# Retention heads: a second set of q and k tiles, the prologue beside the scan, and finalize in two parts

## The chip, the cores and the metric

The kernel runs on all 8 cores of one Trainium2 chip. The cores run the same program on different sequences and exchange nothing. The metric is the device time of the slowest core, in microseconds.

## The reference, cut to what matters

One step of a two-layer diffusion backbone. Layer 0 mixes tokens with gated linear recurrences (HGRN2 and GLA heads), layer 1 with retention in 8 heads of 128 by 128 state. Each layer is bidirectional: one scan per direction, outputs summed. This is layer 1:

```python
def odd_mixer(h, s0, decay_logit, w_in, gn_w, w_out, rope):
    q, k, v, g = jnp.split(h @ w_in, ODD_SPLIT_IDX, axis=-1)
    ...  # heads of 128; k * DK_C ** -0.5
    q, k = apply_grid_rope(q, ...), apply_grid_rope(k, ...)   # latent tokens
    lg = jax.nn.log_sigmoid(decay_logit)       # one decay per head and direction
    o, st = bidir_scan(q, (k, k), v, (lg_f, lg_b), s0)
    o = group_rms_norm(o, gn_w) * jax.nn.silu(g)
    return o @ w_out, st

# S_t = g_t S_{t-1} + k_t v_t^T,  o_t = S_t^T q_t, chunk by chunk, both directions
```

The outputs are the final tokens and the final scan states of the context sequences.

## The kernel before

**Tiling.** A core holds 1536 tokens in six segments of 256, or NB = 12 blocks of 128. The modulated input lies transposed in SBUF as hT (8 tiles of 128 features by 1536 tokens, bf16). Weights of two heads are in SBUF at a time: Wb[0] and Wb[1], where head h uses slot h % 2; columns 0 to 127 are q, then k, then v, then the gate g at 384. o_sb holds 12 blocks of 256 fp32 columns; retention uses only its first 128 columns of each.

**One retention head** consists of these generators, each of which yields after a small step:
- gen_V1(h) (through gen_V and proj_v): for each of the 12 blocks eight 128x128 matmuls into a PSUM bank and a copy by ScalarE to v_sb. 12 steps.
- prologue1(h): two decay ramps, one per direction (VectorE: scale, scan, reciprocal, scale) into EpEm. Then for each third of the tokens ("quad", 512 tokens) the cosine and sine tables are loaded on SP's queue, and for q and then k: a projection of eight 128x512 matmuls (proj_fm), ScalarE's copy xbf, a rotation matmul with Rb, t1 = projection * cos and t2 = rotated * sin and t1 + t2 on VectorE, and two products with the decay ramps, one on VectorE, one on GpSimd, which write the q or k tiles of both directions. 20 steps.
- scan_chain1(h, d), one generator per direction: for each block, method A (score matmul k by q, transposing matmul of k by identity, mask product PT on VectorE, scaled copy ktok by ScalarE), then D of the block before (output matmuls and a copy by ScalarE, or an addition by VectorE at the second visit, to o_sb), then BC (at a segment's start a fresh, loaded or flagged state; the state matmul ktok by v; and rec: S = g S + kv on VectorE, its bf16 copy Sbf on ScalarE; at a segment's end a store of the state on SP). 48 steps.
- finalize(h): square of o_sb, sum over columns, scaling (VectorE), power -0.5 (GpSimd), product into on_bf (VectorE); then per quad the gate projection, SiLU by ScalarE, four transposes of on_bf, and the product of both (VectorE) into ogT.

**Order.** Each engine runs its instructions in the order in which Python emits them. run_interleaved goes round and takes one step of every generator that is alive. So the order is fixed by where steps stand in the rounds, not by costs. FW.op (helper of every instruction) puts in semaphore waits from tokens. Tokens of PSUM banks are exclusive (Tk(..., True)): a reader of such a bank is treated as a writer, so two readers of a bank follow each other. next_pab alternates between two banks, PA and PB, for all projections, V blocks, rotations, gates and transposes. M0 and M1 are the scans' banks, one per direction.

**The loop over heads**, before: round-robin of scan(h, both directions) and gen_V1(h+1); after that, round-robin of finalize(h) and prologue1(h+1). q and k tiles (qk), EpEm and o_sb exist once, xbf, t1 and t2 twice, by turns. The weights of head h+2 are loaded on POOL's queue into head h's slot: q, k, v columns ("early") before the scan, the gate columns ("late") after finalize(h). Before the loop, V of head 0 and then its prologue. After it, out_proj with w_out, whose two halves take the places of the weights.

All matmuls have line 383 in the profile, all tensor_tensor operations 367, all loads 397: these are lines of helpers.

Of the kernel before, what the change touches and what calls it, by code (L numbers as in the profile page):

```python
# [212 lines left out]
def build_program(debug=False):  # L213
# [38 lines left out]
    with ExitStack() as st:  # L252
# [353 lines left out]
        class Blk:  # L606
# [89 lines left out]
            def D(self):  # L696
# [11 lines left out]
                for ci in range(len(self.order)):  # L708
                    r0 = self.order[ci] * self.CH
                    sbi = self.sbf_idx[ci]  # L710
                    ins.append(Sbf_tk[d][sbi])
                    for j, (p0, dk, vc) in enumerate(self.subs):
                        Ob = obk[j][0]
                        mms.append((Ob[r0:r0 + self.CH, 0:128], self.qt[p0:p0 + dk, lo + r0:lo + r0 + self.CH], Sbf[d][sbi][p0:p0 + dk, :], False, True))
                mms_sorted = [m for m in mms if m[3]] + [m for m in mms if not m[3]]
# [132 lines left out]
        try:  # L848
# [81 lines left out]
            def scan_chain(hg, step, d):  # L930
# [5 lines left out]
                for i in range(4):  # L936
# [6 lines left out]
                    else:  # L943
# [6 lines left out]
                    hf_ = lo // NH  # L950
                    blks.append(Blk(b, d, subs, qt_t, kt_t, kd_t, [ptk["qt"][hf_], ptk["kt"][hf_], ptk["kd"][c0], ptk["kd"][c0 + 1]], lo, G_of,
                                    [Gq_tk[d][buf][hf_]], st_dst, s0_src, first, hg % 2))
# [45 lines left out]

            qk = [ar(i * 3 * KB, T, BF16) for i in range(4)]
            qk_tk = [Tk("qk%d" % i) for i in range(4)]  # L1000
# [7 lines left out]
            xbf_tks, t1_tks, t2_tks = [Tk("xbf"), Tk("xbf")], [Tk("t1"), Tk("t1")], [Tk("t2"), Tk("t2")]  # L1008
            EpEm_tk, gam_tk, m128_tk = Tk("EpEm"), Tk("gam"), Tk("m128")
# [3 lines left out]
            arena_tks += qk_tk + xbf_tks + t1_tks + t2_tks + [EpEm_tk, gam_tk, m128_tk, on_tk1, cs_tk]  # L1013
            fw.fence(arena_tks)
# [6 lines left out]

            pcount = [0]

            def prologue1(h):
                slot = h % 2
                W = Wb[slot]
                wtk = W_tk[slot]
                for d in range(2):
                    TS("dve", gam_t, ones128, retd[:, 16 + d * 8 + h:17 + d * 8 + h], None, ALU.mult, None, [gam_tk], [consts_tk, retd_tk])
                    Epd = EpEm[:, d * 128:(d + 1) * 128]  # L1030
                    if d == 0:
                        fw.op("dve", lambda e, Epd=Epd: e.tensor_tensor_scan(out=Epd, data0=gam_t, data1=ones128, initial=1.0, op0=ALU.mult, op1=ALU.min),
                              outs=[EpEm_tk], ins=[gam_tk, consts_tk])
                    else:
                        fw.op("dve", lambda e, Epd=Epd: e.tensor_tensor_scan(out=Epd[:, ::-1], data0=gam_t[:, ::-1], data1=ones128[:, ::-1], initial=1.0,
                                                                             op0=ALU.mult, op1=ALU.min), outs=[EpEm_tk], ins=[gam_tk, consts_tk])
                    fw.op("dve", lambda e, Epd=Epd, d=d: e.reciprocal(out=EpEm[:, 256 + d * 128:256 + (d + 1) * 128], in_=Epd), outs=[EpEm_tk], ins=[EpEm_tk])
                    TS("dve", EpEm[:, 256 + d * 128:256 + (d + 1) * 128], EpEm[:, 256 + d * 128:256 + (d + 1) * 128], KSC, None, ALU.mult, None, [EpEm_tk], [EpEm_tk])
                    yield
                for quad in range(3):  # L1040
                    LOAD("sp", "cs", cs_t[0], cos_d[:, quad * 512:(quad + 1) * 512], [cs_tk])
                    LOAD("sp", "cs", cs_t[1], sin_d[:, quad * 512:(quad + 1) * 512], [cs_tk], fresh=False)
                    for which in range(2):
                        pi_ = pcount[0] % 2
                        pcount[0] += 1
                        xbf_t, t1_t, t2_t = xbf_b[pi_], t1_b[pi_], t2_b[pi_]
                        xbf_tk, t1_tk, t2_tk = xbf_tks[pi_], t1_tks[pi_], t2_tks[pi_]
                        pq, pq_tk = next_pab()
                        proj_fm(W, wtk, 128 * which, 128, quad, pq, pq_tk)
                        fw.op("act", lambda e, pq=pq, xbf_t=xbf_t: e.copy(out=xbf_t, in_=pq[:, 0:512]), outs=[xbf_tk], ins=[pq_tk], cost=0.65)  # L1050
                        pr_, pr_tk = next_pab()
# [15 lines left out]
                        yield  # L1067

            def scan_chain1(h, d):
                blks = []  # L1070
                for i in range(NB):
                    b = i if d == 0 else NB - 1 - i
                    gcol = 127 if d == 0 else 128
                    G_of = (lambda r0, gcol=gcol: EpEm[:, gcol:gcol + 1])
                    st_dst = (lambda seg, d=d, h=h: str_d[seg, d, h])
                    first = o_seen1[h]
                    blks.append(Blk(b, d, subs1, qk[2 * d], qk[2 * d + 1], qk[2 * d + 1], [qk_tk[2 * d], qk_tk[2 * d + 1]], b * 128, G_of, [EpEm_tk],
                                    st_dst, s0r_d[d, h], first, h % 2, ktok_scale=EpEm[:, gcol:gcol + 1], nch=1, maskT=maskT128, mask_tks=[m128_tk]))
                return scan_chain_gen(blks)

            o_seen1 = {h_: set() for h_ in range(8)}
# [24 lines left out]
            out_proj(1, w_out_o_d[0], last=True)  # L1106
        except _Stop:
# [126 lines left out]
```

How the kernel before makes its waits and increments, by code:

```python
            def body(eng):  # L182
                for (waits, fn, incs) in e.recs:
                    for (k, v) in waits:
                        eng.wait_ge(sems[k], v)
                    if fn is None:
                        continue
                    ins = fn(eng)
                    for (k, n) in incs:
                        ins.then_inc(sems[k], n)
```

## Time and profile before

| | us |
|---|---|
| two timed runs | 1780.38 and 1812.11, median 1796.25 |
| the profiled execution's own time | 1778.59 |
| its span (slowest core, core 4) | 1777.0 |
| spans of the eight cores | 1769.8 to 1777.0 |

The cores differ by 7 us, and their mean granted TensorE clocks lie between 0.736 and 0.751 of full speed. Read the profile so: busy time of an engine is the sum of its instructions; the windows give it for a stretch. A timeline lists single instructions (or short runs of equal ones, x2) with start, duration, the engine, the helper's line, the operation and its tiles, and in brackets how long the engine was idle before and what released it. "arena" is the scratch memory in which q, k, t1, t2, EpEm and on_bf lie.

### The profile page before, as it was taken

To read this page: it belongs to the slowest core of one execution; us is meant where nothing else is said; L and a number is where in the kernel's file an instruction comes from. 1 tells how busy PE (TensorE), PEld (TensorE's weight loads), DVE (VectorE), ACT (ScalarE), POOL (GpSimd) and SP (SyncE) were. 2 spreads that over 40 slices of the span, in tenths; PEclk is the share of its full clock that TensorE was granted. 3 is DMA by queue.
4 is the path that set the end of the run, shared out by engine and by line. 5 is a ranking of instruction groups with operands and counts; after the bars stand their busy time and mean duration, and the time that the engine had idled before them with its cause. 6 is when DMAs were issued, how large, how long until landed. Compare 5 with 4: busy or idle time off the path is not lost.

```text
span 1777.0 us, 27138 instructions; the slowest of 8 cores (1769.8 to 1777.0 us)
## 1 busy us (share of the span) xinstructions
PE 1063.7 (60%) x6892; PEld 605.8 (34%) x6892; DVE 1004.2 (57%) x2320; ACT 703.2 (40%) x2224; POOL 205.2 (12%) x259
## 2 busy tenths in 40 slices
PE   0346566556575755575555944666666666676567
PEld 0234334334253343243232423323244242432323
DVE  0266666766757544554455517465665656656648
ACT  0364434435344455444542118334143341423423
POOL 0200000000100000010001020312213122221200
PEclk9998677577687787576657965877868677687679
DMA  9900300300213100001001393213133131311223
GB/s 233 140 4 4 35 14 9 38 7 13 35 16 36 20 4 5 8 8 27 5 10 27 48 117 41 51 37 55 40 56 54 40 51 43 56 35 41 54 50 131
DMA packets 120871, 75.49 MB, mean 42 GB/s; under 512 B 65384, under 2 KB 111236, under 8 KB 120592
## 3 DMA queue, kind: packets, MB, share of 16 engines
q0 software_dynamic: 81168, 33.71, 16.9%
q1 hardware_dynamic: 39552, 40.05, 7.1%
q8 instruction: 61, 1.00, 0.2%
q14 instruction: 90, 0.74, 0.1%
HBM read 90.14 MB, written 17.30 MB: 60 GB/s over the span
## 4 chain that ended last, share of the span: by engine, by line
PE 39%; DVE 22%; issue 14%; ACT 12%; DMA 8%; POOL 2%; SPq 2%; DVEq 1%; ACTq 0%; POOLq 0%
PE PA L383 13%; PE PB L383 10%; PE M L383 8%; DVE arena L367 6%; PE Y L383 4%; ACT arena L364 4%; DVE arena L903 4%; DVE S L376 4%; PE O L383 3%; DMA arena<-ada_w 3%; ACT hT L364 2%; DVE PT L367 2%; DMA arena<-sinT 2%; ACT L364 2%; DMA arena<-ada_b 1%
## 5 line engine op out<-in xcount | busy, mean ns | idle before, releaser
L383 PE MATMUL PA<-hT,W 128*128 128x256 bf16 (+2 forms) x1128 | 258.9, 385 | 72.6 <-DVE arena L367 58.4
L383 PE MATMUL PB<-hT,W 128*128 128x256 bf16 (+2 forms) x984 | 201.2, 361 | 21.2 <-ACT arena L364 11.1
L668 ACT CAST Sbf<-S 128x128 bf16<-128x128 f32 x480 | 130.7, 297 | 175.4 <-DVE S L376 163.7
L383 PEld LDWEIGHTS PA<-hT,W 128*128 128x128 bf16 (+1 forms) x1128 | 124.3, 115 | 174.5 <-issue 124.1
L383 PE MATMUL M<-v_sb,ktok 64*128 64x128 bf16 (+2 forms) x576 | 112.2, 260 | 117.0 <-DVE S L376 47.9
L383 PE MATMUL M<-arena 128*128 128x128 bf16 (+1 forms) x384 | 93.1, 254 | 137.4 <-DVE S L376 100.0
L376 DVE SCALAR_TENSOR_TENSOR S<-S,Gq,M 128x128 f32<-128x128 f32 x288 | 92.2, 344 | 126.8 <-PE M L383 109.0
L383 PEld LDWEIGHTS PB<-hT,W 128*128 128x128 bf16 (+1 forms) x984 | 106.7, 114 | 84.8 <-issue 42.6
L903 DVE RECIPROCAL arena<-arena 128x256 f32<-128x256 f32 x72 | 126.2, 1753 | 7.4
L367 DVE TENSOR_TENSOR arena<-arena 128x256 bf16<-128x256 f32 (+1 forms) x240 | 119.3, 510 | 7.8
L383 PEld LDWEIGHTS M<-v_sb,ktok 64*128 64x128 bf16 (+2 forms) x576 | 50.5, 108 | 179.1 <-issue 171.5
L367 POOL TENSOR_TENSOR arena<-arena 128x512 bf16<-128x512 f32 x48 | 78.2, 1629 | 244.3 <-DVE arena L367 244.3
L364 ACT ACTIVATE arena<-arena 128x64 bf16<-128x64 f32 x312 | 84.7, 343 | 54.6 <-DVE arena L367 52.1
L383 PEld LDWEIGHTS M<-arena 128*128 128x128 bf16 (+1 forms) x384 | 39.6, 103 | 187.9 <-issue 180.9
L376 DVE SCALAR_TENSOR_TENSOR S<-S,arena,M 128x128 f32<-128x128 f32 x192 | 64.1, 347 | 66.2 <-PE M L383 30.4
L364 ACT ACTIVATE ktok<-M,arena 128x128 bf16<-128x128 f32 x192 | 67.5, 366 | 61.7 <-DVE PT L367 43.4
L383 PE MATMUL M<-identb,arena 128*128 128x128 bf16 x336 | 89.8, 282 | 0.0
L383 PE MATMUL PB<-W,hT 128*128 128x128 bf16 (+1 forms) x672 | 67.9, 255 | 34.3 <-ACT arena L364 31.5
L367 DVE TENSOR_TENSOR PT<-M,consts_sb 128x128 bf16<-128x128 f32 x192 | 52.5, 288 | 59.8 <-PE M L383 54.4
L367 DVE TENSOR_TENSOR PT<-M,arena 128x128 bf16<-128x128 f32 x192 | 54.0, 290 | 50.4 <-PE M L383 46.1
L601 POOL MEMSET S<- 128x128 f32 x56 | 12.3, 220 | 606.8 <-DVE S L376 251.8
L383 PE MATMUL O<-v_sb,PT 128*128 128x128 bf16 x192 | 49.1, 281 | 54.3 <-DVE S L376 45.6
(135 smaller groups left out, 1923.0 us busy)
## 6 DMA issues: line engine op xcount, KB each, us to landing
arena<-ada_w POOLq DMA_DIRECT2D x8, 1024.0 KB, 20.6
W<-w_in_odd POOLq DMA_DIRECT2D x32, 256.0 KB, 6.3
x_sb<-x SPq DMA_DIRECT2D x12, 512.0 KB, 19.6
W<-w_in_even POOLq DMA_DIRECT2D x24, 256.0 KB, 8.7
arena<-cosT SPq DMA_DIRECT2D x24, 256.0 KB, 2.7
arena<-sinT SPq DMA_DIRECT2D x24, 256.0 KB, 3.0
st_r<-S SPq DMA_DIRECT2D x96, 64.0 KB, 1.6
y<-x_sb SPq DMA_DIRECT2D x12, 512.0 KB, 2.6
```

The source lines that it names most:

```text
L364: fw.op("act", lambda e: e.activation(out=out, in_=in_, func=func, **kw), outs=outs, ins=ins, cost=ecost("act", out))
L367: fw.op(eng, lambda e: e.tensor_tensor(out=out, in0=in0, in1=in1, op=op), outs=outs, ins=ins, cost=ecost(eng, out))
L376: fw.op("dve", lambda e: e.scalar_tensor_tensor(out=out, in0=in0, scalar=scalar, in1=in1, op0=op0, op1=op1), outs=outs, ins=ins, cost=ecos ...
L383: r = e.matmul(o, lhsT=l, rhs=rh, start=s1, stop=s2)
L601: fw.op("pool", lambda e: e.memset(S32[d][nxt][:, :], 0.0), outs=[S32_tk[d][nxt]])
L668: fw.op("act", lambda e, nbf=nbf, nxt=nxt: e.copy(out=Sbf[d][nbf][:, :], in_=S32[d][nxt][:, :]), outs=[Sbf_tk[d][nbf]], ins=[S32_tk[d][nxt]])
L903: fw.op("dve", lambda e: e.reciprocal(out=Em_t, in_=Em_t), outs=[K_["Em"]], ins=[K_["Em"]], cost=0.8)
```

## The change

The q and k tiles and EpEm get a second set. The first set stays in the arena. In the second, q and k of direction 0 lie as bf16 in the unused columns 128 to 255 of o_sb (12 pieces of 128 columns), q of direction 1 in the arena where the second xbf, t1 and t2 were, k of direction 1 in a new tile qkB3. Head h uses set h % 2. xbf, t1 and t2 are single. A block now gets its own 128-column views of q and k instead of whole tiles and an offset; layer 0's calls are adapted, with the same instructions. finalize takes part="head" (through the product into on_bf), "tail" (the three quads), or "all".

The loop changes: finalize(h-1)'s head part runs alone, then the early loads, then a round-robin of scan(h), gen_V1(h+1), prologue1(h+1) and finalize(h-1)'s tail. The gate columns for head h+1 are loaded after that. Before the loop V and prologue of head 0 run round-robin. After the loop stands the whole of finalize(7), between the loads of the two halves of w_out.

```diff
@@ class Blk, A and D
-  self.kt[p0:p0 + dk, lo:lo + 128], self.qt[p0:p0 + dk, lo:lo + 128]
+  self.kt[p0:p0 + dk, :], self.qt[p0:p0 + dk, :]
...
@@ finalize
-        def finalize(W, wtk, subs_fin, on_bf, on_tks):
+        def finalize(W, wtk, subs_fin, on_bf, on_tks, part="all"):
             for (oc, gcol, ch, gncol) in subs_fin:
+              if part in ("all", "head"):
                 TT("dve", on_bf[:, :, :], o_sb[:, :, oc:oc + 128], o_sb[:, :, oc:oc + 128], ALU.mult, on_tks, o_tk)
...
+              if part in ("all", "tail"):
                 for quad in range(3):
                     pg, pg_tk = next_pab()
@@ retention's tiles
-            qk = [ar(i * 3 * KB, T, BF16) for i in range(4)]
-            xbf_b = [ar(12 * KB, 512, BF16), ar(27 * KB + 512, 512, BF16)]
-            t1_b = [ar(13 * KB, 512), ar(28 * KB + 512, 512)]
-            t2_b = [ar(15 * KB, 512), ar(30 * KB + 512, 512)]
-            EpEm = ar(21 * KB, 512)
+            qkB3 = sb("qkB3", [128, T], BF16)
+            o_spare = o_sb[:, :, 128:256].bitcast(BF16)
+            qk_sets = [[QT(ap2=ar(i * 3 * KB, T, BF16)) for i in range(4)],
+                       [QT(ap3=o_spare[:, :, 0:128]), QT(ap3=o_spare[:, :, 128:256]), QT(ap2=ar(27 * KB + 512, T, BF16)), QT(ap2=qkB3[:, :])]]
+            xbf_t = ar(12 * KB, 512, BF16)
+            t1_t = ar(13 * KB, 512)
+            t2_t = ar(15 * KB, 512)
+            EpEm2 = [ar(21 * KB, 512), ar(30 * KB + 512, 512)]
...
@@ prologue1 and scan_chain1
+                EpEm, EpEm_tk = EpEm2[st_], EpEm_tks[st_]
+                qk, qk_tk = qk_sets[st_], qk_tks[st_]
...
-                        pi_ = pcount[0] % 2
-                        pcount[0] += 1
-                        xbf_t, t1_t, t2_t = xbf_b[pi_], t1_b[pi_], t2_b[pi_]
...
-                            dst = qk[2 * d + which][:, quad * 512:(quad + 1) * 512].rearrange("p (c t) -> p c t", t=128)
+                            dst = qk[2 * d + which].quad(quad)
...
@@ the loop over heads
-            run_interleaved([chain([gen_V1(0), prologue1(0)])])
+            def fin1(h, part):
+                return finalize(Wb[h % 2], W_tk[h % 2], [(0, 384, h, 72 + h)], on_bf1, [on_tk1], part)
+
+            run_interleaved([gen_V1(0), prologue1(0)])
             for h in range(8):
                 slot = h % 2
-                W = Wb[slot]
-                wtk = W_tk[slot]
+                if h >= 1:
+                    run_interleaved([fin1(h - 1, "head")])
                 if h + 2 < 8:
                     load_hg_l1(slot, h + 2, "early")
                 gens = [scan_chain1(h, 0), scan_chain1(h, 1)]
                 if h + 1 < 8:
                     gens.append(gen_V1(h + 1))
+                    gens.append(prologue1(h + 1))
+                if h >= 1:
+                    gens.append(fin1(h - 1, "tail"))
                 run_interleaved(gens)
-                gens = [finalize(W, wtk, [(0, 384, h, 72 + h)], on_bf1, [on_tk1])]
-                if h + 1 < 8:
-                    gens.append(prologue1(h + 1))
-                run_interleaved(gens)
-                if h + 2 < 8:
-                    load_hg_l1(slot, h + 2, "late")
-                else:
-                    load_cols(slot, 0, w_out_o_d[0], slot * 512, 512, True)
+                if h >= 1 and h + 1 < 8:
+                    load_hg_l1((h - 1) % 2, h + 1, "late")
                 checkpoint('rh%d' % h)
+            load_cols(0, 0, w_out_o_d[0], 0, 512, True)
+            run_interleaved([fin1(7, "all")])
+            load_cols(1, 0, w_out_o_d[0], 512, 512, True)
             out_proj(1, w_out_o_d[0], last=True)
```

## Rows read from the trace of the kernel before

**Rows 1.** The page: busy us (share of the span) xinstructions of each engine.
```profile
PE 1063.7 (60%) x6892; PEld 605.8 (34%) x6892; DVE 1004.2 (57%) x2320; ACT 703.2 (40%) x2224; POOL 205.2 (12%) x259
```

**Rows 2.** Windows: busy us (xinstructions) of each engine, PE clock, DMA share, GB/s.
```profile
1287.20:1321.90 34.70, 25.94 (x218) 18.51 (x219) 18.37 (x66) 21.34 (x80) 6.06 (x13) 0.60 0.40 53
1321.90:1361.70 39.80, 22.28 (x89) 8.32 (x88) 26.91 (x39) 5.31 (x9) 11.08 (x7) 0.89 0.15 45
```

**Rows 3.** Timeline, DVE: start, us, operation; first of finalize, heads 0 and 6.
```profile
1172.55 1.76 DVE L367 TENSOR_TENSOR arena<-o_sb 128x1536 bf16<-128x1536 f32 x1
...
1619.75 1.76 DVE L367 TENSOR_TENSOR arena<-o_sb 128x1536 bf16<-128x1536 f32 x1
```

**Rows 4.** Timeline, DVE, finalize of head 7, with nothing beside it.
```profile
1688.87 1.76 DVE L367 TENSOR_TENSOR arena<-o_sb 128x1536 bf16<-128x1536 f32 x1
1690.73 1.75 DVE L761 TENSOR_REDUCE stat<-arena 128x12 f32<-128x1536 bf16 x1
1692.60 0.17 DVE L373 TENSOR_SCALAR stat<-stat 128x12 f32<-128x12 f32 x1
1695.33 1.76 DVE L367 TENSOR_TENSOR arena<-o_sb,stat 128x1536 bf16<-128x1536 f32 x1 [2.56 <-POOL stat L367]
```

**Rows 5.** Timeline, PE: first scan matmul of heads 0 and 7, block 2 of 7.
```profile
1140.53 0.27 PE L383 MATMUL M<-arena 128*128 128x128 bf16 x1 [2.54 <-DVE arena L367]
...
1659.19 0.26 PE L383 MATMUL M<-arena 128*128 128x128 bf16 x1 [2.54 <-DVE arena L367]
...
1664.08 0.26 PE L383 MATMUL M<-arena 128*128 128x128 bf16 x1
```

**Rows 6.** Timeline, ACT: a k copy of the scan and its releaser.
```profile
1288.15 0.37 ACT L364 ACTIVATE ktok<-M,arena 128x128 bf16<-128x128 f32 x1 [4.03 <-DVE PT L367]
```

**Rows 7.** Timeline, DVE: mask products and state updates, both directions at once.
```profile
1299.90 0.49 DVE L367 TENSOR_TENSOR PT<-M,arena 128x128 bf16<-128x128 f32 x2 [0.75 <-PE M L383]
...
1301.12 0.61 DVE L376 SCALAR_TENSOR_TENSOR S<-S,arena,M 128x128 f32<-128x128 f32 x2 [0.73 <-ACT v_sb L581]
```

**Rows 8.** Timeline, DVE: a decay ramp's first and last operation, a gate product.
```profile
1328.09 0.28 DVE L371 TENSOR_SCALAR arena<-consts_sb,retd 128x128 f32<-128x128 f32 x1
...
1330.06 0.23 DVE L371 TENSOR_SCALAR arena<-arena 128x128 f32<-128x128 f32 x1
...
1335.43 0.75 DVE L376 SCALAR_TENSOR_TENSOR ogT<-PB,colsA,sg_q 128x512 bf16<-128x512 f32 x1 [0.85 <-ACT sg_q L364]
```

**Rows 9.** Timeline, PE: V block, projection at 1.2 and at 2.4 GHz, rotation.
```profile
1297.77 0.61 PE L383 MATMUL PA<-W,hT 128*128 128x128 bf16 x8
...
1331.07 3.50 PE L383 MATMUL PA<-hT,W 128*128 128x512 bf16 x8 [5.32 <-DVE arena L367]
...
1347.47 1.89 PE L383 MATMUL PA<-hT,W 128*128 128x512 bf16 x8 [0.21 <-DVE arena L367]
...
1350.28 0.38 PE L383 MATMUL PB<-arena,Rb 128*128 128x512 bf16 x1 [0.93 <-ACT arena L1050]
```

**Rows 10.** Timeline, ACT: copy of a projection before its rotation.
```profile
1349.44 0.59 ACT L1050 CAST arena<-PA 128x512 bf16<-128x512 f32 x1 [3.52 <-PE PA L383]
```

**Rows 11.** Timeline, DVE: rotation product, add and decay product, next table's product.
```profile
1350.13 0.69 DVE L367 TENSOR_TENSOR arena<-PA,arena 128x512 f32<-128x512 f32 x1 [0.63 <-ACT arena L1050]
...
1351.56 1.49 DVE L367 TENSOR_TENSOR arena<-arena 128x512 f32<-128x512 f32 x2
...
1355.15 0.69 DVE L367 TENSOR_TENSOR arena<-PA,arena 128x512 f32<-128x512 f32 x1 [2.10 <-DMA arena<-sinT]
```

**Rows 12.** Timeline, POOL: a decay product.
```profile
1352.46 1.72 POOL L367 TENSOR_TENSOR arena<-arena 128x512 bf16<-128x512 f32 x1 [1.83 <-DVE arena L367]
```

**Rows 13.** Timeline, PE: scan blocks 7 and 8 of head 2; DVE: its finalize.
```profile
1309.88 0.26 PE L383 MATMUL M<-arena 128*128 128x128 bf16 x1
...
1312.12 0.26 PE L383 MATMUL M<-arena 128*128 128x128 bf16 x1
...
1321.95 1.76 DVE L367 TENSOR_TENSOR arena<-o_sb 128x1536 bf16<-128x1536 f32 x1
```

More of the change, by code:

```diff
@@ L997, in build_program, with __init__, blk, quad @@
             checkpoint('norm1')
-            qk = [ar(i * 3 * KB, T, BF16) for i in range(4)]
-            qk_tk = [Tk("qk%d" % i) for i in range(4)]
-            xbf_b = [ar(12 * KB, 512, BF16), ar(27 * KB + 512, 512, BF16)]
-            t1_b = [ar(13 * KB, 512), ar(28 * KB + 512, 512)]
-            t2_b = [ar(15 * KB, 512), ar(30 * KB + 512, 512)]
+            class QT:
+                def __init__(self, ap2=None, ap3=None):
+                    self.ap2, self.ap3 = ap2, ap3
+                def blk(self, bb):
+                    return self.ap2[:, bb * 128:(bb + 1) * 128] if self.ap2 is not None else self.ap3[:, bb, :]
+                def quad(self, q):
+                    if self.ap2 is not None:
+                        return self.ap2[:, q * 512:(q + 1) * 512].rearrange("p (c t) -> p c t", t=128)
+                    return self.ap3[:, 4 * q:4 * q + 4, :]
+            qkB3 = sb("qkB3", [128, T], BF16)
+            o_spare = o_sb[:, :, 128:256].bitcast(BF16)
+            qk_sets = [[QT(ap2=ar(i * 3 * KB, T, BF16)) for i in range(4)],
+                       [QT(ap3=o_spare[:, :, 0:128]), QT(ap3=o_spare[:, :, 128:256]), QT(ap2=ar(27 * KB + 512, T, BF16)), QT(ap2=qkB3[:, :])]]
+            qk_tks = [[Tk("qk%d" % i) for i in range(4)], [Tk("qkB%d" % i) for i in range(4)]]
+            xbf_t = ar(12 * KB, 512, BF16)
+            t1_t = ar(13 * KB, 512)
+            t2_t = ar(15 * KB, 512)
             cs_t = [ar(17 * KB + j * 2 * KB, 512) for j in range(2)]
-            EpEm = ar(21 * KB, 512)
+            EpEm2 = [ar(21 * KB, 512), ar(30 * KB + 512, 512)]
             gam_t = ar(23 * KB, 128)
             m128 = ar(23 * KB + 512, 256)
-            xbf_tks, t1_tks, t2_tks = [Tk("xbf"), Tk("xbf")], [Tk("t1"), Tk("t1")], [Tk("t2"), Tk("t2")]
-            EpEm_tk, gam_tk, m128_tk = Tk("EpEm"), Tk("gam"), Tk("m128")
+            xbf_tk, t1_tk, t2_tk = Tk("xbf"), Tk("t1"), Tk("t2")
+            EpEm_tks, gam_tk, m128_tk = [Tk("EpEm0"), Tk("EpEm1")], Tk("gam"), Tk("m128")
             on_bf1 = ar(24 * KB + 512, T, BF16).rearrange("p (b v) -> p b v", v=128)
@@ L1043, in prologue1 @@
                     for which in range(2):
-                        pi_ = pcount[0] % 2
-                        pcount[0] += 1
-                        xbf_t, t1_t, t2_t = xbf_b[pi_], t1_b[pi_], t2_b[pi_]
-                        xbf_tk, t1_tk, t2_tk = xbf_tks[pi_], t1_tks[pi_], t2_tks[pi_]
                         pq, pq_tk = next_pab()
                         proj_fm(W, wtk, 128 * which, 128, quad, pq, pq_tk)
-                        fw.op("act", lambda e, pq=pq, xbf_t=xbf_t: e.copy(out=xbf_t, in_=pq[:, 0:512]), outs=[xbf_tk], ins=[pq_tk], cost=0.65)
+                        fw.op("act", lambda e, pq=pq: e.copy(out=xbf_t, in_=pq[:, 0:512]), outs=[xbf_tk], ins=[pq_tk], cost=0.65)
                         pr_, pr_tk = next_pab()
@@ L1067, in prologue1 @@
                         yield
+            o_seen1 = {h_: set() for h_ in range(8)}
             def scan_chain1(h, d):
+                st_ = h % 2
+                EpEm, EpEm_tk = EpEm2[st_], EpEm_tks[st_]
+                qk, qk_tk = qk_sets[st_], qk_tks[st_]
                 blks = []
@@ L1073, in scan_chain1 @@
                     gcol = 127 if d == 0 else 128
-                    G_of = (lambda r0, gcol=gcol: EpEm[:, gcol:gcol + 1])
+                    G_of = (lambda r0, gcol=gcol, EpEm=EpEm: EpEm[:, gcol:gcol + 1])
                     st_dst = (lambda seg, d=d, h=h: str_d[seg, d, h])
                     first = o_seen1[h]
-                    blks.append(Blk(b, d, subs1, qk[2 * d], qk[2 * d + 1], qk[2 * d + 1], [qk_tk[2 * d], qk_tk[2 * d + 1]], b * 128, G_of, [EpEm_tk],
-                                    st_dst, s0r_d[d, h], first, h % 2, ktok_scale=EpEm[:, gcol:gcol + 1], nch=1, maskT=maskT128, mask_tks=[m128_tk]))
+                    blks.append(Blk(b, d, subs1, qk[2 * d].blk(b), qk[2 * d + 1].blk(b), qk[2 * d + 1].blk(b), [qk_tk[2 * d], qk_tk[2 * d + 1]], b * 128, G_of,
+                                    [EpEm_tk], st_dst, s0r_d[d, h], first, h % 2, ktok_scale=EpEm[:, gcol:gcol + 1], nch=1, maskT=maskT128, mask_tks=[m128_tk]))
                 return scan_chain_gen(blks)
-            o_seen1 = {h_: set() for h_ in range(8)}
             def gen_V1(h):
                 return gen_V(Wb[h % 2], W_tk[h % 2], 256, 128, h % 2)
-            run_interleaved([chain([gen_V1(0), prologue1(0)])])
+            def fin1(h, part):
+                return finalize(Wb[h % 2], W_tk[h % 2], [(0, 384, h, 72 + h)], on_bf1, [on_tk1], part)
+            run_interleaved([gen_V1(0), prologue1(0)])
             for h in range(8):
                 slot = h % 2
-                W = Wb[slot]
-                wtk = W_tk[slot]
+                if h >= 1:
+                    run_interleaved([fin1(h - 1, "head")])
                 if h + 2 < 8:
```

20 lines of the change are left out of this document (10 added, 10 removed).

## The prediction

> **What bounds the kernel now.** I began with the page: TensorE is busy 60% of the span, VectorE 57% [rows 1], so no engine is near its limit, and order and waits decide. The windows then split a retention head. Its scan stretch lasts 34.7 us, with TensorE granted 0.60 of its clock. The stretch with finalize(h) and prologue1(h+1) lasts 39.8 us at 0.89 [rows 2]. Together they are 74.5 us, with 48.2 of TensorE (25.94 + 22.28) and 45.3 of VectorE: each engine leaves over 26 us of a head unused.
>
> Last I followed the timelines in program order, since each engine takes its instructions in that order. I measure heads from finalize's first VectorE operation: 1172.55 for head 0, 1619.75 for head 6 [rows 3], 1688.87 for head 7 [rows 4]. Heads 1 to 6 take (1619.75 - 1172.55) / 6 = 74.53 us each, head 7 takes 69.1, and head 0, from its first scan matmul at 1140.53 [rows 5], 32.0.
>
> **What the change moves.** Beside scan(h) now run gen_V(h+1), prologue1(h+1) and the tail of finalize(h-1); finalize's head part (square, sum, power, scaling) stands alone before the scan. No arithmetic goes away. The interleaver takes one step of every generator per round. A scan has 48 rounds: 3 for block 0, 4 for each of the other 11, 1 for the last output; block k >= 1 has its score matmuls in round 4k. V has 12 rounds, the prologue 20, the tail 6. All that is added sits in rounds 1 to 20, and rounds 21 to 48 keep the scan as it was.
>
> **Rounds 1 and 2 of a full head.** The head part holds VectorE for 8.2 us, 1688.87 to 1697.09, of which 2.56 are a wait for GpSimd's power [rows 4]. Under it TensorE can do block 0's scores, a V block and one gate projection, no more: ScalarE's k copy waits for the mask product on VectorE [rows 6], because PSUM tokens are exclusive, and V's and the gate's copies queue behind it on ScalarE. Then VectorE does both mask products, 0.5 [rows 7], two decay ramps of 2.2 (1328.09 to 1330.29) and the first gate product, 0.75 [rows 8]. That product frees the PSUM bank for the first q projection, which starts at 8.2 + 0.5 + 4.4 + 0.75 + 0.15 = 14.0.
>
> **Rounds 3 to 20.** The prices: a projection 1.9 us at 2.4 GHz, 3.5 at 1.2, a rotation 0.4 [rows 9]; a ScalarE copy 0.6 [rows 10]; the two rotation products 1.3 and add with decay product 1.5 [rows 11]. From a projection's start to its second product's end: 1351.45 - 1347.47 = 4.0. Each line runs from one projection's start to the next:
> - q0 to k0: q0 at 1.2 GHz, after TensorE's wait, 3.5 + copy 0.6 + product 0.7 + 0.2 of handing over = 5.0; gate 1: 1.9 + SiLU 0.7 + transposes 0.7 + gate product 0.8 = 4.1; gate 2 and its SiLU 2.9. 12.0, so k0 starts at 26.0.
> - k0 to q1: 4.0; then on VectorE, in order, gate product 0.8, both state updates 0.6, add 0.7, mask products 0.5; then ScalarE's k and V copies 0.9. 7.5.
> - q1 to k1: 4.0, flag product 0.3, add 0.7, updates 0.6, ScalarE's copies 0.8. 6.4.
> - k1 to q2: no VectorE step lies between: 1.9 + 0.7 + rotation, output and state matmuls 1.1 = 3.7.
> - q2 to k2: its cosine and sine loads stand on SP's queue behind the state stores of the same round 15, and these wait for updates that VectorE reaches 4.0 + 1.5 + 0.6 = 6.1 after k1's start. A table needs 3.7 us from its release (1351.45) to its first product (1355.15) [rows 11]. So the product starts 9.8 after k1's start, 6.1 after q2's. Both products 1.3, mask products and copies 1.1, matmuls 0.2: 8.7.
> - k2 to block 5's scores: 4.0 + 0.4 = 4.4.
>
> From 26.0 that is 30.7: block 5 begins at 56.7.
>
> **What is free here.** xbf, t1 and t2 lose their second buffers. GpSimd's product starts 0.2 after the add and takes 1.7 [rows 12], so t1 is free 2.2 after the add; the next projection's first product is never that near. Were it late by 0.6 each time, 7 heads x 5 would cost 21 us, which the range takes in. The q/k set that lies strided in o_sb has the same tile shapes: 0, with nothing in the trace to price it otherwise. The W loads stand on POOL's queue between the power and memsets that nobody needs before 14 us; the late load of the gate columns has a whole head of slack.
>
> **Rounds 21 to 48.** A block takes 1312.12 - 1309.88 = 2.24, and from block 7's scores to the end are 12.1 [rows 13]; with two more blocks 16.6. The add, decay and mask products still queued in round 20 add 1.2. The head ends at 56.7 + 17.8 = 74.5, against 74.5. **Six full heads give 0**: what the second stretch gives up comes back as longer rounds.
>
> **The edges.** Head 0 has no head part and no tail: q0 starts at about 4.0, after block 0's scores and three V blocks, but its product waits for the ramps; with k0 no longer behind gates, q1 starts at 18.5, not 33.5. 74.5 - 15.0 = 59.5, against 32.0: +27.5, since it has taken in a prologue. Head 7 has head part and gates, but no V or prologue: 8.2, mask products 0.5, gate product 0.75, updates 0.6, gate 1 at 1.2 GHz with its SiLU 4.1, block 1, gate 2 and their products 4.5 put block 2's scores at 18.6; the rest is 1688.87 - 1664.08 = 24.8 [rows 4, 5]. 43.4, against 69.1: -25.7. The prologue before the loop no longer waits for 12 V blocks of 0.5 us [rows 9] but mixes with them, and its table loads still hold it: -1.
>
> **Sum.** +27.5 + 0 - 25.7 - 1 = +0.8 us. The profiled execution took 1778.59 us, its span 1777.0. 1778.59 + 0.8 = 1779.4; I say 1780. That stands at the lower of the two runs shown, 1780.38, not at their median 1796.25.
>
> **The cost that the trace doesn't show** is one round of scan, projection and V together. From below, it is TensorE's own work in the 42.7 us from q0 to block 5: 3.5, seven projections of 1.9, eight rotations and groups of transposes at 0.4, ten V blocks of 0.5, some 5 of scan: 30. From above, it is my chain with every projection at 1.2 GHz. I take the chain with only the first ones slow; it is nearest to rows 6 and 11, where these same handovers are waited for.
>
> **The rivals.**
> - **The waits fill, faster.** The stretch gets half of the way from 42.7 to 30, 6 us per head, in seven heads: 1780 - 42 = 1738. For it speaks that both engines idle 26 us in each head. Against it, that TensorE's and ScalarE's waits are for a particular product [rows 6, 10], behind which more work is now queued. It decides from 5 us a head. 24%. The Trainium skill, Perfetto Trace Analysis, Optimization Strategy, says that regimes whose most-contended engines differ may gain from interleaving; here neither regime comes near filling an engine but VectorE's 26.9 of 39.8 us [rows 2].
> - **The clock does not hold, slower.** Projections now come between scan steps, with waits before them, and run at 1.2 GHz: 1.6 us more each. Six per full head lie on the chain (gate 0 and q0 are slow already, q2 is under its load): 9.6; six heads 58, head 0 about 6: 1780 + 64 = 1844. It decides when four of the six are slow (6 x 6.4 = 38). For it: the scan stretch is granted 0.60 [rows 2], and after 5.32 us without work a projection took 3.50 [rows 9]. Against: the prologue's own waits of about a microsecond did not lower it, 0.89. 18%. The Trainium skill, TensorE: Matmul & The Clock Gate, HAM oscillation, tells of such falls between bursts; by it some of the six would be slow, by the rows of the prologue none.
> - **The chain is right, with one wait per head more or fewer,** up to 3 us a head: +-20. This belongs to the forecast.
>
> **Chances.** Under 2% (36 us; limits 1743 and 1814) a change can't be told from none. The forecast has 58%, all of it within 2%; faster 24%, slower 18%. Its own range is 1760 to 1803. To hold 8 in 10 the range reaches to the faster rival's 1738, and past the upper limit to 1822, about where four of the six projections are slow (38 + 4).
>
> **What would show it.** Finalize's squares 74 to 75 us apart; q0 14 us behind the square; SP waiting for a state update before q2's cosine load; blocks at 2.24 after block 5; head 0 at 59.5, head 7 at 43.4. The forecast is wrong if block 5 comes before 51 us, or if projections after q0 take 3.5.

## The result and the profile after: 1.3% slower

| | us |
|---|---|
| kernel before, six runs | median 1781.01 |
| changed kernel, seven runs | median 1804.81 |
| ratio of the changed kernel to the one before | 1.0131, interval 1.0116 to 1.0146 |
| profiled execution of the changed kernel, and its span | 1802.77 and 1801.2 |

All ratios here leave disturbed executions out, so where a median and a ratio disagree, the ratio counts. The change costs 24 us, where +0.8 was forecast. Its page, against [rows 1]: 7.7 us more of TensorE (slower matmuls, the same number), 16.8 more of VectorE.

```profile
PE 1071.4 (59%) x6892; PEld 605.8 (34%) x6892; DVE 1021.0 (57%) x2320; ACT 699.2 (39%) x2224; POOL 197.0 (11%) x259
```

The timeline of VectorE (start, duration, operation) gives the squares that mark heads, as [rows 3, 4]: heads 0, 6 and 7 of the changed kernel.

```profile
1200.14 1.76 DVE L367 TENSOR_TENSOR arena<-o_sb 128x1536 bf16<-128x1536 f32 x1
...
1670.14 1.76 DVE L367 TENSOR_TENSOR arena<-o_sb 128x1536 bf16<-128x1536 f32 x1
...
1712.55 1.76 DVE L367 TENSOR_TENSOR arena<-o_sb 128x1536 bf16<-128x1536 f32 x1
```

And TensorE's first scan matmul of head 0, as [rows 5]:

```profile
1137.58 0.26 PE L383 MATMUL M<-arena 128*128 128x128 bf16 x1 [3.24 <-DVE arena L367]
```

Between them lies the whole account, with the forecast beside it:

| stretch | before | after | difference | forecast |
|---|---|---|---|---|
| up to head 0's first scan matmul | 1140.53 | 1137.58 | -3.0 | -1 |
| from there to head 0's finalize | 32.0 | 62.6 | +30.5 | +27.5 |
| six full heads | 6 x 74.53 | 6 x 78.33 | +22.8 | 0 |
| head 7 | 69.1 | 42.4 | -26.7 | -25.7 |
| the rest of the span | 88.1 | 88.7 | +0.5 | 0 |
| sum | | | +24.2 | +0.8 |

The loss is in the full heads. Here is TensorE in one of them, whose square starts at 1434.15: the first q projection, gate 1, k0, q1, k1, q2, then block 4's state matmuls, k2 and block 5's scores.

```profile
1448.13 3.57 PE L383 MATMUL PB<-hT,W 128*128 128x512 bf16 x8 [2.02 <-DVE ogT L376]
...
1453.31 3.57 PE L383 MATMUL PB<-hT,W 128*128 128x512 bf16 x8 [0.21 <-DVE arena L367]
...
1461.84 1.89 PE L383 MATMUL PB<-hT,W 128*128 128x512 bf16 x8 [0.28 <-ACT sg_q L364]
...
1469.44 2.57 PE L383 MATMUL PB<-hT,W 128*128 128x512 bf16 x8
...
1476.14 1.89 PE L383 MATMUL PA<-hT,W 128*128 128x512 bf16 x8
...
1479.64 1.89 PE L383 MATMUL PA<-hT,W 128*128 128x512 bf16 x8
...
1488.67 0.52 PE L383 MATMUL M<-v_sb,ktok 128*128 128x128 bf16 x2 [4.53 <-ACT ktok L364]
...
1489.06 3.57 PE L383 MATMUL PA<-hT,W 128*128 128x512 bf16 x8
...
1495.83 0.26 PE L383 MATMUL M<-arena 128*128 128x128 bf16 x1 [1.55 <-DVE S L376]
```

| from the square to | q0 | k0 | q1 | k1 | q2 | k2 | block 5 | end |
|---|---|---|---|---|---|---|---|---|
| forecast | 14.0 | 26.0 | 33.5 | 39.9 | 43.6 | 52.3 | 56.7 | 74.5 |
| measured, this head | 14.0 | 27.7 | 35.3 | 42.0 | 45.5 | 54.9 | 61.7 | 78.9 |
| mean of the six full heads | 14.0 | 27.3 | 35.0 | 41.5 | 45.0 | 54.7 | 61.1 | 78.3 |

The steps of order were right to a few tenths. What is longer is gate 1 at 3.57 us (+1.7 up to k0), the wait for the tables (9.4 from q2 to k2, not 8.7), and k2 at 3.57 with what follows (6.8, not 4.4). On the mean of the six heads these three are +1.3, +1.0 and +2.0 us; block 5 to the end takes 17.2 instead of 17.8, and the rest adds 0.1. k2 takes 3.57 in all six heads, gate 1 3.23 on the mean (3.57 in four, 3.23 and 1.89 in the others), q1 2.43. The windows of the same head (columns as in [rows 2]) show the granted clock at the lower level in the stretches of gate 1 and k2, the second and the fourth, and in the fifth, where little but the scan is left:

```profile
1434.15:1448.10 13.95, 6.17 (x35) 3.48 (x34) 10.49 (x16) 1.73 (x6) 5.29 (x6) 0.62 0.75 105
1448.10:1457.00 8.90, 7.85 (x20) 2.60 (x21) 1.78 (x4) 1.27 (x5) 0.00 (x0) 0.50 0.00 0
1457.00:1489.00 32.00, 20.84 (x163) 12.16 (x161) 18.30 (x35) 11.03 (x38) 5.80 (x6) 0.87 0.14 44
1489.00:1493.00 4.00, 3.62 (x9) 1.02 (x9) 1.87 (x2) 0.89 (x4) 1.71 (x1) 0.50 0.00 0
1493.00:1513.04 20.04, 12.61 (x81) 7.33 (x82) 15.33 (x51) 10.66 (x39) 2.92 (x6) 0.50 0.22 34
```

The tables' wait, on SP's queue and on VectorE: both state stores, the cosine and the sine load, and the first rotation product of the third quad.

```profile
1482.01 0.83 SPq L400 DMA_DIRECT2D st_r<-S  x2
...
1482.93 0.38 SPq L397 DMA_DIRECT2D arena<-cosT  x1
...
1483.37 0.42 SPq L397 DMA_DIRECT2D arena<-sinT  x1
...
1486.58 0.69 DVE L367 TENSOR_TENSOR arena<-PA,arena 128x512 f32<-128x512 f32 x1 [4.38 <-DMA arena<-sinT]
```

SP stands still until the state updates of round 15, as the forecast had it. VectorE then waits 4.38 us for the sine table. TensorE waits 4.53 us for block 4's k copy, and the next projection is a slow one.

### The profile page after: what moved, and what is told of

It reads as the page before. It is cut to its first block, busy times and chain, and to the rows that moved or that the text cites. A ratio compares the mean times of both kernels' runs of the same rounds, so it can differ in the third digit from the quotient of the medians.

```text
span 1801.2 us, 26870 instructions; the slowest of 8 cores (1793.7 to 1801.2 us)
## 1 busy us (share of the span) xinstructions
PE 1071.4 (59%) x6892; PEld 605.8 (34%) x6892; DVE 1021.0 (57%) x2320; ACT 699.2 (39%) x2224; POOL 197.0 (11%) x259
## 4 chain that ended last, share of the span: by engine, by line
PE 38%; DVE 22%; issue 16%; ACT 13%; DMA 6%; POOL 2%; SPq 2%; DVEq 1%; ACTq 0%; POOLq 0%
PE PB L383 14%; PE PA L383 9%; PE M L383 8%; DVE arena L367 6%; ACT arena L364 4%; PE Y L383 4%; DVE S L376 4%; DVE arena L903 4%; PE O L383 4%; DMA arena<-ada_w 3%; ACT hT L364 2%; POOL stat L367 2%; DVE PT L367 2%; DMA arena<-sinT 1%; ACT L364 1%
## 5 line engine op out<-in xcount | busy, mean ns | idle before, releaser
L383 PE MATMUL PB<-hT,W 128*128 128x256 bf16 (+2 forms) x1248 | 290.2, 390 | 35.5 <-ACT arena L364 11.1
L383 PEld LDWEIGHTS PB<-hT,W 128*128 128x128 bf16 (+1 forms) x1248 | 136.6, 116 | 143.7 <-issue 92.0
L383 PE MATMUL PA<-hT,W 128*128 128x256 bf16 (+2 forms) x864 | 179.8, 364 | 8.0 <-ACT v_sb L581 4.5
L383 PE MATMUL M<-arena 128*128 128x128 bf16 (+1 forms) x288 | 69.1, 253 | 102.0 <-DVE S L376 90.5
L367 DVE TENSOR_TENSOR arena<-arena 128x256 bf16<-128x256 f32 (+2 forms) x228 | 127.2, 571 | 3.5 <-DVE arena L367 0.5
L383 PEld LDWEIGHTS PA<-hT,W 128*128 128x128 bf16 (+1 forms) x864 | 96.7, 115 | 65.5 <-issue 30.1
L383 PE MATMUL PA<-W,hT 128*128 128x128 bf16 (+1 forms) x816 | 84.4, 260 | 4.8 <-DVE arena L367 2.1
L367 DVE TENSOR_TENSOR arena<-PB,arena 128x512 f32<-128x512 f32 x48 | 33.0, 687 | 74.4 <-ACT arena L1064 72.6
L367 DVE TENSOR_TENSOR arena<-PA,arena 128x512 f32<-128x512 f32 x48 | 33.0, 688 | 72.8 <-ACT arena L1064 35.9
L383 PEld LDWEIGHTS PA<-W,hT 128*128 128x128 bf16 x816 | 65.5, 114 | 14.2 <-issue 9.5
```

What stands on the lines that cost most here:

```text
L367: fw.op(eng, lambda e: e.tensor_tensor(out=out, in0=in0, in1=in1, op=op), outs=outs, ins=ins, cost=ecost(eng, out))
L383: r = e.matmul(o, lhsT=l, rhs=rh, start=s1, stop=s2)
```

## The experiments

In the table, "per head" is (start of head 6's GpSimd power - start of head 0's) / 6 in the run's own trace; "gain" is against the changed kernel, the difference of the two ratios to the kernel before, times 1780 us. By the intervals a gain is known to 4 to 7 us, and to 12 to 14 us for "tables early and clock kept", "no GpSimd products" and "head part in the rounds". Means over heads are of the six full heads, heads 1 to 6, in the run's own trace.

| run | ratio to before, interval | gain, us | per head, us |
|---|---|---|---|
| before | 1 | | 74.5 |
| changed kernel | 1.0131 (1.0116 to 1.0146) | 0 | 78.3 |
| tables early | 0.9984 (0.9967 to 1.0002) | 26 | 74.7 |
| clock kept, q0 and gate 1 | 1.0017 (0.9988 to 1.0046) | 20 | 75.5 |
| clock kept, third quad | 1.0055 (1.0038 to 1.0073) | 14 | 76.5 |
| tables early and clock kept | 0.9866 (0.9803 to 0.9929) | 47 | 72.1 |
| prologue half only | 1.0069 (1.0045 to 1.0092) | 11 | 76.0 |
| finalize half only | 1.0142 (1.0115 to 1.0170) | -2 | 79.0 |
| no GpSimd products | 1.0112 (1.0035 to 1.0188) | 3 | 78.6 |
| head part in the rounds | 0.9889 (0.9820 to 0.9957) | 43 | 71.0 |
| head part in rounds, tables early | 0.9763 (0.9728 to 0.9799) | 66 | 67.0 |
| the same, clock kept at q0 | 0.9748 (0.9710 to 0.9787) | 68 | 67.4 |
| before, tables early | 1.0007 (0.9974 to 1.0039) | | 74.5 |
| before, clock kept | 0.9897 (0.9873 to 0.9922) | | 71.8 |

**1. Table loads early.**

```diff
+                    if quad == 0:
                         LOAD("sp", "cs", cs_t[0], cos_d[:, 0:512], [cs_tk])   # and the sine
...
                         TT("dve", t2_t, pr_[:, 0:512], cs_t[1], ALU.mult, [t2_tk], [pr_tk, cs_tk])
+                        if which == 1 and quad + 1 < 3:
+                            LOAD("sp", "cs", cs_t[0], cos_d[:, (quad + 1) * 512:(quad + 2) * 512], [cs_tk])   # and the sine
```

> The changed kernel with one edit: the cosine and sine loads of the next quad are emitted right after the last rotation product that reads the old tables, not two rounds later, so that they stand on SP's queue ahead of the state stores. Theory A (late tables, and the clock that falls during the wait, are the part of a full head that my sum missed): the first rotation product of the third quad, 7 us after its projection's start in the changed kernel's trace, comes some 2.8 us earlier, and its k projection runs at 1.9 instead of 3.57 us: 2.8 to 4.4 us per head with a prologue, seven of them, 20 to 30 us: 1775 to 1785, at the kernel before or a little under it. Theory B (the rounds are a chain through VectorE and the PSUM banks, and the tables' wait only takes the place of others): under 1 us per head, 1798 to 1805.

Measured: 1777.54 us, 26 less than the changed kernel. In its trace the two loads stand ahead of the stores; VectorE's wait is 1.66 instead of 4.38 us, and in the head shown the third k projection, k2, takes 2.50 instead of 3.57:

```profile
1464.41 0.34 SPq L397 DMA_DIRECT2D arena<-cosT  x1
...
1464.81 0.42 SPq L397 DMA_DIRECT2D arena<-sinT  x1
...
1466.26 0.82 SPq L400 DMA_DIRECT2D st_r<-S  x2
...
1468.10 0.69 DVE L367 TENSOR_TENSOR arena<-PA,arena 128x512 f32<-128x512 f32 x1 [1.66 <-DMA arena<-sinT]
...
1470.58 2.50 PE L383 MATMUL PA<-hT,W 128*128 128x512 bf16 x8
```

This head is the best of the six for k2: it takes 3.57 in three of them, and 3.29, 2.50 and 2.71 in the others, 3.20 on the mean. Of the 3.7 us that a head becomes shorter, 2.8 lie between q2 and k2 (the wait), 0.4 between k2 and block 5 (the slow projection) and 0.5 ahead of q2. So Theory A holds in its size and for the wait, and only in small part for the clock: shortening the wait doesn't bring k2 back to 1.9. This edit alone brings the changed kernel back to the kernel before.

**2. TensorE's clock kept up before q0.**

```diff
+            def warm(n):
+                PE([(O[0][:, 128:256], identb[:, :], identb[:, :], True, True)] * n, [O_tk[0]], [cb_tk])
...     # finalize's tail, after gate 0's SiLU
+                    if fill is not None and quad == 0:
+                        fill(60)
...     # prologue1, before the first q projection
+                        if h >= 2 and quad == 0 and which == 0:
+                            warm(30)
```

> The changed kernel with work added that computes nothing: 60 matmuls of 128x128 on TensorE after the first gate projection, while it waits for finalize's head part, and 30 more before the first q projection, into an unused part of a PSUM bank. Theory A (the two slow 128x512 projections after the head part, q0 and gate 1 at 3.57 us, are TensorE at 1.2 GHz after its idle time): both run at 1.9, 3.3 us less per full head, of which the fillers give back at most 1: 2.3 to 3.3 x 6 = 14 to 20 us, 1785 to 1791. Theory B (their length does not matter, VectorE's order sets the rounds): no change, or up to 1 us slower per head for the fillers, 1803 to 1811.

Measured: 1783.82, 20 less. TensorE: the 30 idle matmuls, q0, gate 1.

```profile
1447.62 3.27 PE L383 MATMUL O<-identb 128*128 128x128 bf16 x30
...
1450.73 1.89 PE L383 MATMUL PB<-hT,W 128*128 128x512 bf16 x8
...
1454.23 2.26 PE L383 MATMUL PB<-hT,W 128*128 128x512 bf16 x8 [0.42 <-DVE arena L367]
```

Gate 1 takes 2.26 in this head and 1.89 in the other five. On the mean q0 and gate 1 take 1.95 us each, instead of 3.57 and 3.23: 2.9 us, and a head becomes 2.9 shorter. Theory A; the gain is at the upper end of its range.

**3. The clock in the third quad alone.** As in 2, but `warm(70)` before the decay product of quad 2's q, in round 17.

> The changed kernel, tables as they are, with 70 idle 128x128 matmuls on TensorE in round 17 of heads that carry a prologue, where TensorE waits 4.5 us for block 4's k copy before the third k projection; they compute nothing. It parts the two things that the early tables gave (26 us: 2.7 us of wait and 1.1 us of a slow projection per head, as its trace shows). Theory A (the slow projection is a consequence of that wait and lies on the chain): the projection takes 1.9 instead of 3.57 us: 1.3 to 1.7 x 7 = 9 to 12 us less than the changed kernel, 1791 to 1795. Theory B (only the wait counts, block 5 is held by VectorE either way): 1800 to 1806.

Measured: 1789.69, 14 less. The idle matmuls and k2:

```profile
1478.46 4.07 PE L383 MATMUL O<-identb 128*128 128x128 bf16 x70
...
1484.98 2.82 PE L383 MATMUL PA<-hT,W 128*128 128x512 bf16 x8
```

k2 takes 2.82 in this head, 2.71 in one other and 1.89 in the remaining four, with the waits for the tables left. So its slow clock lies on the path: from k2 to block 5 a head becomes 1.5 us shorter. Theory A; the gain is a little over its range. The idle matmuls cost 0.5 us between q2 and k2, and another 0.9 are won ahead of q2, where gate 1 takes 2.67 on the mean instead of 3.23; why, no run shows. The scan behind gives nothing: block 5 to the end of the head takes 17.2 us in both. Runs 1 and 3 together say that the wait and k2's clock are two costs, since shortening the wait left k2 slow (3.20) and filling it made k2 fast (2.18 on the mean).

**4. Tables early and the clock kept (1 and 2 together).**

> Both edits of the two earlier runs together: table loads emitted early, and the 60 + 30 idle matmuls that keep TensorE's clock up. Alone the first took 26 us off the changed kernel and the second 20. Theory A (two separate pieces of a head, the wait before the third k projection and the slow q0 and gate 1): they add, 1755 to 1762. Theory B (the same slack is counted twice, one hides the other): 1772 to 1777.

Measured: 1757.67. 26 + 20 = 46 was to be expected of two separate pieces, 47 came.

**5. The two halves of the change.** First the prologue beside the scan, finalize whole and alone after it:

```diff
-                if h >= 1:
-                    run_interleaved([fin1(h - 1, "head")])
...
-                if h >= 1:
-                    gens.append(fin1(h - 1, "tail"))
                 run_interleaved(gens)
+                run_interleaved([fin1(h, "all")])
```

> Only the prologue half of the change: scan(h), V(h+1) and prologue(h+1) run round-robin, and the whole of finalize(h) stands alone after them, before the next scan; loads as in the kernel before. It tells what deferring finalize's tail is worth. Theory A (the tail's three gate steps beside the scan cost nearly what they cost alone, since q0 waits for them): alone finalize takes 17.5 us [as for head 7 before], the rest of a head 62, as head 0 of the changed kernel took: 79.5 per head against 78.3: +1 per head, head 7 cheaper by its 14: 1800 to 1812. Theory B (finalize's head part in front of the scan is what makes the change slow): below 1795.

Measured: 1791.50, under both of Theory A's ends. The rounds without gate steps are much shorter than I took from head 0: from q0 (1447.89) to k2 (1481.54) they take 33.7 us, in the changed kernel 40.9 (1448.13 to 1489.06). The numbers side with B: deferring finalize is the worse half.

Then finalize's head part and tail as in the change, the prologue alone after the scan (`run_interleaved([prologue1(h + 1)])`):

> Only the finalize half of the change: head part of finalize(h-1), then scan(h), V(h+1) and finalize's tail round-robin; prologue(h+1) stands alone after them. Theory A (rounds that carry a projection beside the scan are as long as the two apart): head part and scan with the tail 45 us, the prologue alone about 31 (29.4 from its first q projection to the scan for head 0 before): 76 per head, against 74.5 before and 78.3 in the changed kernel: 1785 to 1795. Theory B (the prologue beside the scan does save time, and only the head part costs): over 1810.

Measured: 1808.07, beyond Theory A's range, short of B's. A head takes 79.0, not 76. The prologue by itself was mis-sized: it has the tables' wait, the slow projection after it, and, with one t1 buffer, a wait for GpSimd's product. And the first operation of finalize's head part, the square, now follows GpSimd's last product and takes 2.82 us instead of 1.76. On VectorE, TensorE, VectorE, VectorE:

```profile
1424.41 0.69 DVE L367 TENSOR_TENSOR arena<-PA,arena 128x512 f32<-128x512 f32 x1 [2.88 <-DMA arena<-sinT]
...
1425.24 3.57 PE L383 MATMUL PA<-hT,W 128*128 128x512 bf16 x8 [2.61 <-DVE arena L367]
...
1439.06 0.69 DVE L367 TENSOR_TENSOR arena<-PA,arena 128x512 f32<-128x512 f32 x1 [1.36 <-POOL arena L367]
...
1441.86 2.82 DVE L367 TENSOR_TENSOR arena<-o_sb 128x1536 bf16<-128x1536 f32 x1
```

So a wait for the single t1 buffer appears where no other work stands between two projections. Neither half alone gains; together they are no worse than the second.

**6. No products on GpSimd** (`TT("dve", ...)` in both places).

> The changed kernel with all decay products on VectorE, none on GpSimd. In its trace a VectorE decay product takes 1.4 to 1.7 us beside a GpSimd one where it takes 0.69 alone, and a flag product 1.29 instead of 0.28. Theory A (the two share access to SBUF, and VectorE stands while GpSimd works, about 1 us per head on the chain near block 5, the rest hidden): VectorE gets 0.69 x 6 more work and loses about 4 us of stretching: no change within 5 us, 1798 to 1808. Theory B (VectorE has room and the waits for GpSimd count): over 8 us faster, under 1795.

Measured: 1802.24, Theory A, with 78.6 us per head against 78.3. VectorE's longer products beside GpSimd's are not what made the change slow. GpSimd and VectorE side by side, and a product of VectorE that started before GpSimd's, in the changed kernel:

```profile
1467.90 1.27 POOL L367 TENSOR_TENSOR qkB<-arena 128x512 bf16<-128x512 f32 x1 [8.13 <-DVE PT L367]
...
1468.01 1.70 DVE L367 TENSOR_TENSOR o_sb<-arena 128x512 bf16<-128x512 f32 x1
...
1480.99 0.69 DVE L367 TENSOR_TENSOR o_sb<-arena 128x512 bf16<-128x512 f32 x1
```

**7. Finalize's head part inside the rounds.**

```diff
-                if h >= 1:
-                    run_interleaved([fin1(h - 1, "head")])
...
-                    gens.append(fin1(h - 1, "tail"))
+                    gens.append(fin1(h - 1, "all"))
```

> The changed kernel, with finalize(h-1)'s head part no longer alone before the scan: the whole of finalize is one more generator beside scan(h), V and prologue, its four first steps in rounds 1 to 4, before block 0's output in round 5. Theory A (the 14 us before q0 are a sum on VectorE, of which TensorE uses almost nothing, and they delay everything behind): mask products and ramps go first, q0 can start at about 4 and its products at about 9 to 10, so 3 to 5 us less per full head, 1775 to 1787. Theory B (the gate steps only move to later rounds, and the sum of the chain is the same): 1797 to 1806.

Measured: 1760.08, 43 less, more than Theory A had. VectorE now takes block 0's mask products first, then ramps and head part by turns, and q0 starts under them, 7.1 us after the mask products (VectorE's mask products, square and sum; then TensorE's q0):

```profile
1415.16 0.57 DVE L367 TENSOR_TENSOR PT<-M,arena 128x128 bf16<-128x128 f32 x2
...
1417.83 1.75 DVE L367 TENSOR_TENSOR arena<-o_sb 128x1536 bf16<-128x1536 f32 x1
...
1421.61 1.75 DVE L760 TENSOR_REDUCE stat<-arena 128x12 f32<-128x1536 bf16 x1
...
1422.25 3.19 PE L383 MATMUL PB<-hT,W 128*128 128x512 bf16 x7 [3.93 <-ACT v_sb L581]
```

A full head takes 71.0 instead of 78.3, and 7 us of that are won up to q0. The steps that the change puts alone ahead of the scan are nearly as dear as they look: 8.2 us under which TensorE has a V block and a gate projection only.

**8. The best of both.** 7 with the early tables:

> Finalize's head part inside the rounds, and the early table loads. Alone they took 43 and 26 us off the changed kernel. Theory A (the wait for tables in the third quad and the slow k projection after it are still in the trace of the version with the head part in the rounds, 3.57 us at 2.9 us of wait): they add nearly, 1736 to 1744. Theory B (without the tables' wait the same time is lost on the gate steps, which now lie in rounds 5 to 10): 1752 to 1760.

Measured: 1738.36, ratio 0.9763, Theory A: a version that beats both kernels, at 67.0 us per head. q0 and k2 are still slow in it.

```profile
1340.16 3.57 PE L383 MATMUL PB<-hT,W 128*128 128x512 bf16 x8 [4.50 <-ACT v_sb L581]
...
1378.63 3.43 PE L383 MATMUL PA<-hT,W 128*128 128x512 bf16 x8
```

With 45 idle matmuls ahead of q0 besides:

> The same with 45 idle 128x128 matmuls on TensorE after the first V block of a full head, before q0, computing nothing. Theory A (q0 still starts at 1.2 GHz): q0 takes 1.9 instead of 3.5 us, of which VectorE's queue hides a part: 0.5 to 1.6 us per head, 4 to 10 us under the run without them. Theory B (q0 is covered by the head part on VectorE): the same time as without them, within 3 us.

Ratio 0.9748 against 0.9763, intervals overlapping: no difference that can be told. The idle matmuls did their part, and q0 takes 1.89 us in all six full heads; yet a head takes 67.4 us against 67.0.

```profile
1338.62 1.89 PE L383 MATMUL PB<-hT,W 128*128 128x512 bf16 x8 [1.49 <-ACT v_sb L581]
```

That speaks for Theory B, q0's length is covered in this order; that it is the head part on VectorE which covers it was not tried.

**9. The same two edits on the kernel before.**

> The kernel before the change with the early table loads alone. Theory A (in the kernel before, the tables' wait cost 2.1 us in one quad of each head and some 4 in the prologue before the loop): 7 x 2.1 + 2 = 15 us less and the same projections at 2.4 GHz, 1763 to 1770, so that most of what the early loads gave the changed kernel is not specific to its structure. Theory B (the loads were harmful only on SP's queue behind the state stores, as the change puts them): 1776 to 1781.

Measured: 1779.12, ratio 1.0007: nothing. The loads were already issued when the tables came free; SP issues the cosine load at 1351.69, VectorE's product comes 3.5 us later, as before [rows 11].

```profile
1351.69 0.33 SPq L397 DMA_DIRECT2D arena<-cosT  x1
```

```profile
1355.19 0.69 DVE L367 TENSOR_TENSOR arena<-PA,arena 128x512 f32<-128x512 f32 x1 [1.99 <-DMA arena<-sinT]
```

Theory B: the place behind the stores is what the change brings in.

> The kernel before the change, with 60 idle 128x128 matmuls in finalize ahead of its first gate projection, where TensorE has nothing for 5.3 us and the projection then takes 3.50 us. Theory A (a slow projection after idle time costs its 1.6 us in this structure as well): 1.6 x 8 = 13 us less at most, 1765 to 1772. Theory B (VectorE's finalize steps are the longer way to the same point): 1776 to 1781.

Measured: 1762.15, ratio 0.9897, 18 us less than the kernel before, more than Theory A had. Ahead of the first gate projection of a head (seven of eight matmuls recorded):

```profile
1320.53 3.51 PE L383 MATMUL O<-identb 128*128 128x128 bf16 x60
...
1325.87 1.67 PE L383 MATMUL PA<-hT,W 128*128 128x512 bf16 x7 [1.82 <-DVE arena L367]
```

What Theory A left out is the third k projection of a head: in the seven prologues beside finalize in the kernel before it takes 2.83, 3.42, 1.89, 3.19, 3.46, 3.48 and 1.89 us, with the idle matmuls 1.89 in six and 2.93 in one.

## Why the prediction was wrong

- **Order of the rounds, q0 at 14.0, head 7, head 0: right**, within 0.0, 1.0 and 3.1 us. The rows that this rested on, exclusive banks and ScalarE's k copy behind the mask product [rows 6], held.
- **"Six full heads give 0": wrong by 3.8 us each, 22.8 in all.** That is the step that failed, and it failed in the size of terms. I priced every projection after q0 at 1.9 us. Over the six heads gate 1 takes 3.23 on the mean, q1 2.43 and k2 3.57, which is most of the 1.3 us lost up to k0 and of the 2.0 lost from k2 to block 5. Runs 2 and 3 make q0 and gate 1, and then k2, faster, and get back 20 and 14 us (q0's share, which I had, is in the 20, and 0.9 us per head of the 14 are not k2's). My own sign of being wrong, projections after q0 at 3.5, is what came, and it stood in the trace of the kernel before. I read the third k projection in one head, where it took 1.89 us; in five of the seven it took 2.83 to 3.48, behind the same wait of 1.8 us. TensorE beside the finalize of heads 1 and 2 before:

```profile
1280.02 3.42 PE L383 MATMUL PA<-hT,W 128*128 128x512 bf16 x8 [1.83 <-DVE arena L367]
...
1355.98 1.89 PE L383 MATMUL PA<-hT,W 128*128 128x512 bf16 x8 [1.82 <-DVE arena L367]
```

- **The tables' wait** was placed rightly behind the state stores; from q2 to k2 I had 8.7 us, measured were 9.7 on the mean. What I did not carry on is that it leaves TensorE idle for 4.5 us and that the projection behind it is slow in every full head. Run 1 takes 2.8 us per head of the wait away and little of the slow projection: 26 us, as much as the whole loss, though all but 1.0 us per head of the wait stood in my sum. Run 9 shows that this place on SP's queue did not exist before.
- **The rival "the clock does not hold"** had the right mechanism and price (1.6 us each) and was given 18%. Its point was to be four slow projections of six; two were slow, gate 1 and k2, and q1 in part. The argument against it, that the prologue's own waits did not lower the clock, held for the one head I had read. The same mechanism was in the kernel before (run 9: 18 us), so the clock does not explain the difference by being there, only by the projections it now falls on, beside the new wait. The Trainium skill, TensorE: Matmul & The Clock Gate, HAM oscillation, was nearer to the outcome than the prologue's rows, which I followed.
- **The rival "the waits fill"** did not happen. What kept it away is in part the order chosen, not the chain as such: with the head part in the rounds and the tables early the same work takes 67.0 us per head. The Trainium skill, Perfetto Trace Analysis, Optimization Strategy, says only that interleaving such regimes may help; runs 7 and 8 (0.9889 and 0.9763) fit it, the change as made (1.0131) does not.
- **"Free" t1 buffer:** right for the changed kernel as argued; not tried by itself, as the arena has no room left for a second one. In the finalize-only run it is a wait of 1.36 us.

Head 0's 3.1 us over the forecast lie in the same places: its q1 came 1.0 us earlier than forecast, but from q2 to k2 it took 10.7 us, not 8.7, and k2 took 3.57. What stays open is why run 3 also shortened gate 1, and what in TensorE's work between two projections decides which of them is slow.

## What to carry to other kernels

When work is put beside a loop whose engines each keep program order, follow each queue to the first instruction that waits for something late: a load emitted "when it is needed" behind a store that waits leaves the next engine waiting for its latency (4.38 us here). Price matmuls behind a stretch in which TensorE waits (1.8 to 5.7 us here) at the slow level, in the new order too, and read a price from several heads of the old trace, not from one. And look for the part that stands alone: here it was worth more than the whole change.

## What the runs showed of the hardware

- Matmuls that compute nothing, put into TensorE's waits, shortened the projection after the wait from 3.57 to 1.89 us (q0), from 3.57 to 1.89 in four heads and to 2.71 and 2.82 in two (k2) and, in the kernel before, from 3.50 to 1.67 for seven of its eight matmuls. In the profiled execution of run 2 a granted clock of 0.81 appeared, neither of the usual two, with projections of 2.26 us (windows, columns as in [rows 2]: q0's stretch, then gate 1's to k0's). Cores 0 to 3 have 23 projections of 2.26 or 2.27 us among those recorded whole, cores 4 to 7, with the same idle matmuls, one. So the idle matmuls alone don't bring it; what grants it wasn't tried.

```profile
1450.70:1452.60 1.90, 1.90 (x12) 0.71 (x9) 0.00 (x0) 0.06 (x1) 0.00 (x0) 1.00 0.00 0
1454.20:1464.00 9.80, 9.48 (x62) 5.01 (x62) 3.55 (x6) 2.88 (x9) 1.26 (x1) 0.81 0.00 1
```

- A VectorE product with two SBUF inputs takes 1.70 us when GpSimd's product started just before, and 0.69 when VectorE was first. The Trainium skill, SBUF — State Buffer, Who interferes with whom, says that a VectorE instruction with two SBUF inputs and a GpSimd instruction that reads SBUF share an access, and that the one which comes first holds it to its end; the rows under run 6 agree (1467.90 before 1468.01). In the changed kernel it cost nothing measurable.
